# Eighteen Winograd pairs instead of fourteen: eight gate units leave the compression and the prompt attention

## The edit

Four more pairs of gate tiles are computed ahead of the compression (18 instead of 14). The compression keeps six gate units of ten: no filler ahead of a step but at the first and the ninth, two eighths behind each step as before. The prompt attention keeps four gate units of eight, an eighth of a unit per step instead of a quarter. At the entry of the attention the four last filler parts are cut in three and one around `turn_blocks(0)`, ScalarE takes the evacuation of the last late unit and a wait for a store behind the first exponentials, and in the attention's loop the evacuation of a finished head (`out_heads`) stands ahead of the step's own copy.

```diff
-        NPAIR = 14
+        NPAIR = 18
         NFORM = 7 * NPAIR
         LASTP = NPAIR - 1
-        NCOMP = 10
-        ATT = 8
-        NA = (8, 9)
+        NCOMP = 6
+        ATT = 4
+        NA = (6, 7)
         N = tuple(n - (8 - ATT // 2) for n in NA)
         STEPS = 32
         SPU = STEPS // ATT
         FIRST_LATE = 4 + 2 * (NPAIR - 10)
 
-        BEFORE = [12] + [2] * 7 + [8] + [2] * 7
+        BEFORE = [12] + [0] * 7 + [4] + [0] * 7
         AFTER = [2] * 16
...
             scores(0)
-            late_fill(4)
+            late_fill(3)
             turn_blocks(0)
+            late_fill(1)
...
             act.sem_inc(o_evac, 1)
-            end_late(NCOMP + 2)
-            act.wait_ge(new_stored, 16 * 6)
...
             exps(0)
+            act.wait_ge(new_stored, 16 * 6)
             turned_blocks(0)
+            end_late(NCOMP + 2)
             for g in range(STEPS):
...
+                if s % 4 == 0 and g > 0:
+                    out_heads(g // 4 - 1)
                 act.wait_ge(pt_ready, g + 1)
                 act.wait_ge(pv_done, g + 1)
                 act.activation(pT[:, 0, 0:n], pb[5][:, 0:n], copy).then_inc(pt_evac[0], 1)
-                if s == 4 or g == 0:
-                    if g > 0:
-                        out_heads(rnd * 2)
-                elif s == 0:
-                    out_heads(rnd * 2 - 1)
```

## The program it belongs to

```python
h = x @ w_in + b_in            # columns: [u | z_pool | q | kv of 3 branches | g_nsa | z_nsa | g_mrg]
def compress(k, pe, w1, w2):   # per block of 32 rows, for keys and for values
    blk = k.reshape(B, n, 32, 2, 128) + pe[:, None, :]
    return silu(einsum('bnjhd,jde->bnhe', blk, w1)) @ w2
# attention per head: compressed blocks + selected blocks + window, each a masked softmax,
#   o = g0 * o_cmp + g1 * o_sel + g2 * o_win
a = (y_pool * silu(z_pool)) @ w_up_pool
b = (o * silu(z_nsa)) @ w_up_nsa
h = (sigmoid(g_A) * a + sigmoid(g_B) * b) @ w_out
y = layer_norm(ALPHA * x + h)
```

## Where the time went without the edit

| | |
|---|---|
| median of 3 runs | 1631.27 us (1627.4 to 1632.33) |
| profiled execution, its own time | 1624.92 us |
| its span | 1623.4 us |
| PE busy | 1583.5 us (98%) |
| DVE busy | 921.3 us (57%) |
| ACT busy | 567.3 us (35%) |
| DMA | 253.90 MB, mean 156 GB/s |

### Profiler output for the unedited kernel

How to read it: one execution, slowest core, us unless ns; L and a number is a source line. 1 busy time by engine, 2 the same in 40 slices (tenths; PEclk the granted TensorE clock), 3 DMA queues, 4 the chain that set the end, 5 groups by cost and what they waited for, 6 DMA issues and landing times.

```text
span 1623.4 us, 33592 instructions
## 1 busy us (share of the span) xinstructions
PE 1583.5 (98%) x12819; PEld 1540.0 (95%) x12819; DVE 921.3 (57%) x1598; ACT 567.3 (35%) x863; POOL 172.0 (11%) x327
## 2 busy tenths in 40 slices
PE   8999999999999998999999999999999999999995
PEld 7999999999999998889889999899999999999995
DVE  5977777746544433656555556644534444555775
ACT  4544444432211123334432333533323333333331
POOL 0000000000000000000000551462000000000000
PEclk9999999999999999999999999999999999999998
DMA  8466554488678673212108465666234444577683
GB/s 226 131 207 181 174 169 132 134 207 261 204 198 244 186 228 88 59 40 59 58 23 259 109 169 139 171 161 181 66 104 132 139 140 140 153 219 225 194 244 101
DMA packets 367055, 253.90 MB, mean 156 GB/s; under 512 B 19709, under 2 KB 353155, under 8 KB 366130
## 3 DMA queue, kind: packets, MB, share of 16 engines
q1 hardware_dynamic: 318930, 186.58, 41.4%
q0 software_dynamic: 16256, 43.11, 8.4%
q10 hardware_dynamic: 31744, 22.56, 5.0%
HBM read 230.73 MB, written 30.27 MB: 161 GB/s over the span
## 4 chain that ended last, share of the span: by engine, by line
PE 89%; DVE 4%; ACT 2%; DMA 2%; SPq 1%; ACTq 1%; DVEq 1%; issue 1%
PE bank L830 12%; PE bank L831 12%; PE bank L832 12%; PE bank L947 6%; PE bank L948 6%; PE bank L946 6%; PE bank L999 6%; PE bank L1296 4%; PE bank L1297 4%; PE bank L1298 4%; PE bank L1087 2%; DVE wl L818 2%; PE bank L1155 1%; PE bank L856 1%; PE bank L857 1%; PE bank L1172 1%
## 5 line engine op out<-in xcount | busy, mean ns | idle before, releaser
L830 PE MATMUL bank<-xh,wh 128*128 128x260 f32 x1280 | 368.1, 288 | 0.9 <-DVE wl L818 0.6
L831 PE MATMUL bank<-xl,wh 128*128 128x260 f32 x1280 | 361.5, 282 | 0.0
L832 PE MATMUL bank<-xh,wl 128*128 128x260 f32 x1280 | 361.3, 282 | 0.0
L818 DVE TENSOR_TENSOR wl<-wst,wh 128x2048 fp32r<-128x2048 f32 (+1 forms) x111 | 220.1, 1982 | 173.3 <-ACT wh L813 173.1
L813 ACT ACTIVATE wh<-wst 128x2048 fp32r<-128x2048 f32 (+1 forms) x111 | 185.2, 1668 | 180.4 <-PE bank L832 133.5
L830 PEld LDWEIGHTS bank<-xh,wh 128*128 128x128 f32 x1280 | 241.1, 188 | 3.5 <-issue 2.0
L831 PEld LDWEIGHTS bank<-xl,wh 128*128 128x128 f32 x1280 | 241.1, 188 | 0.0
L832 PEld LDWEIGHTS bank<-xh,wl 128*128 128x128 f32 x1280 | 241.1, 188 | 0.0
L1296 PE MATMUL bank<-xh,wh 128*128 128x264 f32 (+1 forms) x512 | 147.3, 288 | 0.0
L831 PE MATMUL bank<-yl,wh 128*128 128x260 f32 x512 | 144.4, 282 | 0.0
L1298 PE MATMUL bank<-xh,wl 128*128 128x264 f32 (+1 forms) x512 | 144.4, 282 | 0.0
(11 more groups left out here) (361 smaller groups left out, 3372.1 us busy)
## 6 DMA issues: line engine op xcount, KB each, us to landing
wst<-in_w_in SPq DMA_DIRECT2D x48, 1024.0 KB, 6.6
wst<-in_w_out SPq DMA_DIRECT2D x32, 1024.0 KB, 5.9
wst<-in_w_in SPq DMA_DIRECT2D x56, 512.0 KB, 4.2
sig<-merge_gates POOLq DMA_DIRECT2D x32, 260.0 KB, 2.9
stage<-in_cache_cmp_k SPq DMA_DIRECT2D x64, 128.0 KB, 3.2
stage<-in_cache_cmp_k ACTq DMA_DIRECT2D x64, 128.0 KB, 3.4
stage<-in_cache_cmp_v SPq DMA_DIRECT2D x64, 128.0 KB, 3.3
stage<-in_cache_cmp_v ACTq DMA_DIRECT2D x64, 128.0 KB, 3.5
```

Source lines behind the costliest of these rows:

```text
L818: dve.tensor_tensor(wl[:, b, 0:k], wst[:, b, 0:k], wh[:, b, 0:k].bitcast(F32), ALU.subtract).then_inc(w_lo[b], 1)
L830: pe.matmul(bank[:, 0:HALF], wh[:, b, k, :], hi[:, rows], start=(at == 0), stop=False)
L831: pe.matmul(bank[:, 0:HALF], wh[:, b, k, :], lo[:, rows], start=False, stop=False)
L832: last = pe.matmul(bank[:, 0:HALF], wl[:, b, k, :], hi[:, rows], start=False, stop=end)
```

## Measured

New time over old: 1.0209, so slower.

The changed kernel takes 1664.1 us (median of 5, 1660.3 to 1665.1) against 1627.4 us before (median of 5): ratio 1.0209, 95% interval 1.0190 to 1.0227. It is slower by 2.1%. The profiled execution has a span of 1662.6 us, 39.2 us more than before.

A forecast was written before the change was run, and what follows sets the result against it. TensorE was taken to set the time nearly everywhere. The terms -10.5 (pairs), +15 (compression) and +17 (attention) were summed to +21 us, about 1651 us; 1650 us was expected, range 1630 to 1665, slower at 0.67.

The forecast's parts named there:

- The pairs: Ahead of the compression: four added pairs cost 80.5 us, eight direct units removed save 91 us, TensorE gains about 10.5 us.
- The compression: Hidden layers wait for page transposes: about 0.7 us lost per step, 10 us over fourteen steps, plus perhaps 5 us more.
- The 5 us set aside for such steps: In the compression: page transfers with less time to land and the change from K to V pages cost perhaps 5 us.
- The attention: VectorE's copy, queued behind the row maxima, comes no earlier: 0.5 us lost in most of 32 steps, about 17 us.

The follow-up runs named there:

- the first set of filled gaps: The changed kernel with matmuls that nobody reads put before hidden layers 1, 8, 9 and 12, those of layer 8 behind a wait: 1663.6 us, ratio 1.0219.

## Looking back

### Why the prediction was right in direction and too small

**The main cause.** Slower was forecast, 1650 us in a range of 1630 to 1665, and 1664.1 us came. The direction was right and the size was not: some 20 us of loss were forecast, 36.7 us came. The change moved 91.0 us of filler matmuls (gate tiles put between other work) out of two stages in which VectorE needs time between two of TensorE's products, and paid 79.9 us for them elsewhere, as four Winograd pairs. Only 43.3 us of the 91.0 us came back there: 15.0 us of 45.5 in the compression, 28.3 us of 45.5 in the attention. Of the 47.7 us that did not, 32.3 us are new idle time of TensorE and 9 us matmuls at the lower clock behind idle gaps. The sum of the spans is +79.9 - 15.0 - 28.3 + 2.6 = +39.2 us. That it is the filler and not the pairs was shown with the pairs left at fourteen: with four gates left out of the compression alone that stage gave back 20.9 us of 45.5, and with four left out of the attention alone that stage took 188.5 us, as in the changed kernel.

**The sum of the forecast.** Its terms, -10.5 + 15 + 17, add to 21.5 us, which on the 1631.3 us measured before gives 1653 us and not 1651; and 0.5 us in each of 32 steps is at most 16 us, not 17. Neither matters beside what follows.

**The pairs** were forecast to gain 10.5 us over direct units (80.5 against 91 us). They took 79.9 us. This step holds.

**The compression** was forecast to lose 15 us of what was taken out: 0.7 us in each of fourteen steps, and 5 us for late pages and the change from keys to values. It lost 30.5 us. This is the term that was mis-sized. The mechanism was the right one: a hidden layer now starts behind VectorE's page transposes instead of behind filler, a regular step of the keys takes 11.1 us instead of the 10.3 us that TensorE's own work needs, and with three quarters of the late transposes left out of ten steps the stage fell from 206.9 to 198.3 us and the kernel to 1655.4 us. Two things went beyond the forecast. First, the steps are not alike. The regular ones lost about what was forecast or less, 0.2 to 0.6 us of idle time each; but where VectorE also splits a weight tile, has the wide transposes to do, or waits for pages, and where TensorE waits for weights, it sat idle for 1.7 to 3.6 us. Seven such stretches hold 18.0 of the stage's 21.4 us of idle time (the whole stage had 1.8 us before, so 19.6 us are new). The 5 us set aside for such steps were too few. Second, the forecast put the clock at nothing: behind four of these gaps the granted clock was at its lower level, and four hidden layers took 10.34, 9.08, 10.09 and 9.05 us instead of 7.3 to 7.4 us, 9 us in all. When the gaps were filled with matmuls that nobody reads, these layers took 7.3 to 7.4 us again, and the stage fell to 201.1 us, the kernel to 1658.7 us, though it did more. Idle time and low clock add: 19.6 + 8.9 = 28.5 us, nearly all of the 30.5.

The Trainium skill, in "TensorE: Matmul & The Clock Gate", section "What's actually happening", says that the throttled rate is the engine's default and that activity releases it. The trace agrees: 0.50 of full clock from 465.6 to 470.0 us, right behind 2.15 us in which TensorE did nothing. Other gaps of that length were followed by full clock (last section).

**The attention** was forecast to lose 17 us; it lost 17.2 us, and this agreement was partly luck. The forecast spread 0.5 us over most steps, for a copy that stands behind the row maxima in VectorE's queue. Such waits are there: 20 of them, 10.0 us together, 0.5 us in the mean (before, 6 waits of 3.0 us in all). But 9.6 us more sit in four waits of 2.03 to 2.52 us that the forecast did not have: there VectorE's queue is held for the next gate weights, first waiting for ScalarE and then 2.3 us of its own work, and TensorE waits for the copy behind it. With that work cut in pieces over seven steps the stage took 180.2 us instead of 188.4 and the kernel 1654.6 us. Against these 9.6 us stands a gain that was not forecast either: the new order at the entry won 5 to 8 us (with eight units kept in the attention and the new order the stage took 208.9 us instead of 216.7; with the order put back in the changed kernel 193.7 us instead of 188.4). Without it the filler's removal loses 22 to 25 us of 45.5.

**The rest of the kernel** was taken as unchanged and came out 2.6 us longer. In the changed kernel two stretches of 50 us there (from 1034 and from 1134 us) show a mean clock of 0.97, where the same work of the kernel before has 1.00: 3% of 50 us, twice, is of the right size. It goes with the new order: with the old order put back in the changed kernel the rest took 775.9 us again and both stretches had a clock of 1.00, at the same idle time, while the six other kernels with the new order took 776.9 to 778.9 us. How an order of work in the attention acts on the clock 150 us behind it is not shown.

**What stays open.** The parts overlap: less waiting also means fewer low-clock layers, so the 8.6 us of the transposes and the 5.8 us of the filled gaps cannot simply be added. About 2 us of the compression's loss has no name. In the attention TensorE's idle time rose by 12.7 us (from 7.3 to 20.0); the other 4.5 us of the 17.2 have no name. How much earlier page transfers alone would win was not tried.

### What to carry to other kernels

Filler is worth the wait that it hides. Here 91.0 us of it gave back 43.3 us when it was moved away. Before it is taken out of a stage, set what is left of TensorE's own work in one step against the longest chain of the other engines in that step (here 3.67 us from the end of a hidden layer through ScalarE and VectorE to the next, 499.25 to 502.92 us, against 3.1 us of filler and second layer), and do so for the worst kinds of steps, not the regular one. Where the chain is longer, cut the other engines' long pieces first (a 2.3 us split done in four parts, and the 1.9 us one ahead of it in three, gave 9.5 us here), and only then thin the filler. No run here shows that the move then pays: even with the split in pieces the kernel took 1654.6 us, against 1627.4 us before.

### What the runs showed of the hardware that was not expected

An idle gap of 2.0 to 3.6 us cost TensorE more than its own length, since the next 3 to 6 us could run at a granted clock of 0.50. It did not always happen, and the length of the gap alone does not decide it: behind 2.15 us of idle time one hidden layer took 10.34 us in the changed kernel, and behind 2.19 us the same layer took 7.41 us in the kernel with fewer transposes; another took 9.0 us behind 2.27 us in the changed kernel, and 10.6 us behind 2.24 us in the one with the first set of filled gaps. In the same way a stretch of 50 us with 3.9 us of idle time, in the rest of the kernel, had a mean clock of 0.97 with the new order of the attention and 1.00 with the old one. What decides it stays open. Matmuls without a purpose, put ahead of the wait, kept the clock up: 30 of them took 3.72 us. Put behind a wait that had already left TensorE idle for 3.8 us, the same 30 ran at the low clock and took 6.22 us.
